# Hybrid decoder block on Trainium2: up quads of two token groups in turn, earlier loads of merge group 1, late u stores on ScalarE's queue

## The chip, the cores and the metric

The kernel runs on the 8 cores of one Trainium2 chip. Each core works on its own 4096 tokens, with no exchange between cores. A core has TensorE (matrix products; PE in the profile), VectorE (DVE), ScalarE (ACT), GpSimd (POOL) and SyncE (SP), which here only starts DMA transfers. DMA transfers can be started by SyncE, ScalarE and GpSimd (SPq, ACTq and POOLq in the profile). The metric is the device time of one execution in microseconds, that of the slowest core.

## The reference

One layer: projections, retention, sliding-window attention, a gated merge of the two, and an MLP with squared ReLU. The part that the change touches is the last four lines:

```python
h = rmsnorm(x, pre_mix_norm[l])
proj = h @ w_in[l]
...
y_r = ret @ w_ret_out[l]
y_s = swa @ w_swa_out[l]
merged = jax.nn.sigmoid(gate_r) * y_r + jax.nn.sigmoid(gate_s) * y_s
x = x + rmsnorm(merged @ w_out[l], post_mix_norm[l])
h = rmsnorm(x, pre_mlp_norm[l])
u = jnp.square(jax.nn.relu(h @ w_up[l]))
x = x + rmsnorm(u @ w_down[l], post_mlp_norm[l])
```

The model width is 1024, u has 4096 columns. Matrices go to TensorE in bf16.

## The kernel before

Every engine has its instruction order written out by hand, and semaphores order the engines among each other. A core works in five stages: a prefix that computes the retention state of the tokens before its own; a first stage (projection, retention, attention) over 32 chunks of 128 tokens; the merge over 16 groups of 256 tokens (`pe_second` and its like); up (`pe_up`); and down (`pe_down`).

*Merge.* Group g reads `xTg[g % 2]` (rows of h, transposed), `retTg[g % 2]` and `swaTg[g % 2]`, all stored to DRAM by the first stage and loaded back, the last two with a transposing DMA (`sp_group_x`, `sp_group_ret`, `sp_group_swa`). Group 0 is loaded while the first stage still runs; its first part stands among the last chunk's matmuls. The loads of group 1 stand in `sp_second`, behind waits for all stores of the first stage:

```python
        for i in range(2):
            sp.wait_ge(st_ret[i], 16 * (NT // 2))
            sp.wait_ge(st_swa[i], 16 * (NT // 2))
        loads(1)
```

These buffers lie over tiles of the first stage (`gpre`, `xin`, `xs`, `bias`, `sg` and others), whose last use decides when a load may start. In the first stage SyncE also issues the transposes `PTs<-P` of the attention weights, which TensorE needs for the window output (L713).

*Up.* The product of h and `w_up` is made by Strassen's scheme, seven products in place of eight. The work is cut into 64 quads: quad n has token group g (512 tokens, 8 groups) and weight block q (8 blocks, `wu[q]`, 1792 KB each). Seven products of 8 matmuls make a quad; they read `hT[g % 2]` (h of the group, transposed, from DRAM) and the five sums `hb[g % 2]`, which VectorE makes from hT (`dve_sums`). ScalarE copies the first product (`ud`, L1592), takes the ReLU of the four results, and squares two of them into `uo[n % 3]` (L1606); GpSimd squares the other two. SyncE stores `uo` to DRAM as `u_s`, in two pieces of 256 KB, and a square of quad n waits until the store of quad n - 3 has landed. Before the stage, `wu` 0 and 1 are loaded by SyncE during the merge, and 2 to 7 by ScalarE at its end (`load_wu`, L1455).

*Down.* Again Strassen's scheme, over 16 groups of 256 tokens: products 4, 5, 1, 2, 3, 7, 6 in this order, with weights `wv[p]` (two halves of 1 MB each, `sp_wv`, L1854), the u rows `uT[g % 2]` (2 MB, `sp_u`) and sums of them `uc` (`dve_u_sums`). Weights and `uT` are loaded in the last 11 quads of up, over buffers of up that are no longer read. The add that prepares product 7 (L1981) writes over buffers of the up stage and so waits until all u stores have landed.

## Time and profile before

| | |
|---|---|
| runs | 2016.11, 2017.6 and 2282.14 us, median 2017.6 us |
| profiled execution | 2022.72 us; span of its slowest core (core 2) 2021.2 us, of the eight cores 2010.1 to 2021.2 |
| busy share of the span | PE 96%, PE weight loads 68%, DVE 59%, ACT 41%, POOL 39% |
| DMA | 368 MB, mean 182 GB/s; SyncE's queue 331 MB, GpSimd's 22.6 MB, ScalarE's 11.0 MB |
| chain that ended last | PE 78%, DMA 9%, DVE 4%, ACT 3% |
| stages on core 2, about | merge from 694, up from 1199, down from 1611 us |

The run of 2282.14 us was disturbed and is not used. The page of the profile shows one execution on its slowest core: how long each engine was busy, which wait ended each idle time, and the chain of work that ended last. In a timeline row, "x32" means 32 instructions that follow each other without a gap, and the bracket behind a row tells how long the engine had been idle before it and what it waited for. ScalarE's and SyncE's DMA rows tell how long issuing took, not the transfer.

### The profile page before, as it was taken

How to read it: one execution, taken by the hardware profiler on the slowest of the kernel's cores; microseconds unless marked ns; L12 is line 12 of the kernel's file. 1: busy time of each engine (PE TensorE's matmuls, PEld its weight loads, DVE VectorE, ACT ScalarE, POOL GpSimd, SP SyncE). 2: the span in 40 equal slices, each digit the busy share in tenths (PEclk: the TensorE clock that was granted, in tenths of full speed). 3: DMA queues.
4: the chain of work that ended last, by engine and by line, in shares of the span. 5: the costliest groups of instructions: out<-in, count | busy, mean ns of one | idle time of the engine just before them, and what ended most of it. 6: DMA issues, size and time to landing. Idle time of an engine off the chain costs nothing.

```text
span 2021.2 us, 49579 instructions; the slowest of 8 cores (2010.1 to 2021.2 us)
## 1 busy us (share of the span) xinstructions
PE 1935.6 (96%) x16298; PEld 1371.8 (68%) x16428; DVE 1184.2 (59%) x2283; ACT 836.5 (41%) x1820; POOL 787.2 (39%) x1008
## 2 busy tenths in 40 slices
PE   6998999999999989999999998999999989999997
PEld 3556666677777777787877877888888734444443
DVE  4875777777887534444444455666666645555553
ACT  4544555555555423233232335666666501111111
POOL 4303544444442335455522222666663312222221
PEclk9999999999999999999999999999999999999999
DMA  9958998988879896876556355565655865444441
GB/s 170 206 97 178 185 209 185 211 194 213 194 171 162 152 234 176 253 217 188 150 140 171 115 165 207 167 187 183 189 186 169 293 265 184 170 167 177 167 173 68
DMA packets 343578, 368.00 MB, mean 182 GB/s; under 512 B 214816, under 2 KB 269216, under 8 KB 338464
## 3 DMA queue, kind: packets, MB, share of 16 engines
q1 hardware_dynamic: 327168, 331.26, 57.9%
q0 software_dynamic: 15296, 22.55, 8.1%
q10 hardware_dynamic: 864, 11.01, 1.6%
q8 instruction: 138, 2.26, 0.5%
q14 instruction: 112, 0.92, 0.2%
HBM read 210.87 MB, written 125.83 MB: 167 GB/s over the span
## 4 chain that ended last, share of the span: by engine, by line
PE 78%; DMA 9%; DVE 4%; issue 4%; ACT 3%; SPq 1%; POOL 1%; DVEq 0%; ACTq 0%; POOLq 0%
PE bank L1872 18%; PE bank L1541 12%; PE bank L1200 10%; PE bank L594 10%; PE bank L1193 8%; PE bank L588 7%; PE bank L1255 5%; DMA PTs<-P 3%; DMA u_s<-uo 3%; PE bank L396 2%; PE bank L406 2%; DMA xb<-xprev 1%; ACT P L817 1%; PE bank L713 1%; DVE uf L1684 1%
## 5 line engine op out<-in xcount | busy, mean ns | idle before, releaser
L1541 PE MATMUL bank<-hb,wu 128*128 128x256 bf16 x2560 | 304.0, 274 | 14.1 <-ACT u L1619 9.1
L1872 PE MATMUL bank<-wv,uc 128*128 128x512 bf16 x1255 | 281.6, 381 | 9.1 <-DVE f L1981 7.8
L1541 PEld LDWEIGHTS bank<-hb,wu 128*128 128x128 bf16 x2560 | 249.5, 98 | 48.1 <-issue 17.9
L594 PE MATMUL bank<-winA,xT 128*128 128x512 bf16 (+1 forms) x1225 | 243.3, 345 | 3.3
L1200 PE MATMUL bank<-xTg,wg 128*128 128x256 bf16 x2048 | 235.9, 274 | 3.5 <-DMA xTg<-xT_s 3.3
L1872 PEld LDWEIGHTS bank<-wv,uc 128*128 128x128 bf16 x1280 | 125.6, 98 | 160.4 <-issue 10.6
L1200 PEld LDWEIGHTS bank<-xTg,wg 128*128 128x128 bf16 x2048 | 200.8, 98 | 31.3 <-issue 3.9
L588 PE MATMUL bank<-xT,winA 128*128 128x128 bf16 x3336 | 202.4, 219 | 0.0
L588 PEld LDWEIGHTS bank<-xT,winA 128*128 128x128 bf16 x3336 | 189.2, 98 | 7.4
L594 PEld LDWEIGHTS bank<-winA,xT 128*128 128x128 bf16 x1288 | 113.9, 98 | 107.1 <-issue 0.6
L1403 POOL TENSOR_TENSOR mT<-t,t 128x512 bf16<-128x512 f32 x64 | 81.3, 1270 | 201.5 <-DVE t L1364 201.5
L1541 PE MATMUL bank<-hT,wu 128*128 128x256 bf16 x1024 | 133.1, 273 | 0.6 <-ACT ud L1592 0.6
L2014 POOL TENSOR_TENSOR dss<-dss 128x1 f32<-128x1 f32 x32 | 11.5, 360 | 306.0 <-ACT junk L1917 306.0
L1193 PE MATMUL bank<-retTg,wro 128*128 128x256 bf16 x1024 | 123.8, 275 | 2.2 <-DMA swaTg<-swa_s 2.2
L817 ACT ACTIVATE P<-bank,nm 128x256 bf16<-128x256 f32 x256 | 105.4, 470 | 46.6 <-DVE nm L911 43.8
L1737 POOL TENSOR_TENSOR uo<-u 128x512 bf16<-128x512 f32 x64 | 67.5, 1055 | 145.2 <-ACT u L1596 144.9
L1872 PE MATMUL bank<-wv,uT 128*128 128x512 bf16 x501 | 116.1, 382 | 0.7 <-issue 0.2
L1361 DVE TENSOR_TENSOR t<-bank,sgr 128x512 f32<-128x512 f32 x64 | 44.2, 691 | 121.7 <-PE bank L1193 121.7
L1917 ACT ACTIVATE junk<-bank 128x512 bf16<-128x512 f32 x32 | 19.1, 597 | 224.0 <-DVE y L1988 192.0
L1255 PE MATMUL bank<-wo,mT 128*128 128x512 bf16 x496 | 109.8, 379 | 2.0 <-POOL mT L1403 1.1
L1193 PEld LDWEIGHTS bank<-retTg,wro 128*128 128x128 bf16 x1024 | 100.9, 99 | 14.7 <-issue 2.4
L1541 PEld LDWEIGHTS bank<-hT,wu 128*128 128x128 bf16 x1024 | 100.3, 98 | 13.2 <-issue 1.4
(139 smaller groups left out, 3308.7 us busy)
## 6 DMA issues: line engine op xcount, KB each, us to landing
u_s<-uo SPq DMA_DIRECT2D x128, 256.0 KB, 3.5
uT<-u_s SPq DMA_DIRECT2D x16, 2048.0 KB, 7.9
xin<-x SPq DMA_DIRECT2D x32, 512.0 KB, 5.7
xres<-x SPq DMA_DIRECT2D x32, 512.0 KB, 5.0
out<-xres SPq DMA_DIRECT2D x32, 512.0 KB, 2.8
cx<-out SPq DMA_DIRECT2D x16, 1024.0 KB, 5.6
out<-cx SPq DMA_DIRECT2D x32, 512.0 KB, 2.7
wv<-wv_s SPq DMA_DIRECT2D x14, 1024.0 KB, 15.9
```

The source lines that it names most:

```text
L396: ins = pe.matmul(bank[2 + i % 2][:], lhsT=pxT[i % 2][:, k, :], rhs=wk[:, k, :], start=(k == 0), stop=(k == 7))
L588: ins = pe.matmul(bank[b][:, t * 128:(t + 1) * 128], lhsT=lhs(k), rhs=xT[c % 3][:, k, :], start=(k == 0), stop=(k == 7))
L594: ins = pe.matmul(bank[b][:, off:off + n], lhsT=xT[c % 3][:, k, :], rhs=winA[:, k, c0:c0 + n], start=(k == 0), stop=(k == 7))
L817: ins = act.activation(out=P[:, half, g * 2 + r, :], in_=bank[(6 if half == 0 else 4) + g][:, r * 256:(r + 1) * 256], func=AF.Exp, scale=- ...
L1193: ins = pe.matmul(bank[b][:, t * 256:(t + 1) * 256], lhsT=w[:, k, c0 + t * 128:c0 + (t + 1) * 128], rhs=src[:, k, :], start=(k == 0), stop ...
L1200: ins = pe.matmul(bank[b][:, t * 256:(t + 1) * 256].rearrange("p (c t) -> p c t", c=2), lhsT=wg[:, k, c0 + t * 128:c0 + (t + 1) * 128], rh ...
L1255: ins = pe.matmul(bank[4 + 2 * cc + ct][:], lhsT=mT[g % 2][:, dt, cc * 128:(cc + 1) * 128], rhs=wo[:, dt, ct * 512:(ct + 1) * 512], start= ...
L1361: dve.tensor_tensor(out=t1[n % 2][:], in0=bank[2][:], in1=sgr[n % 2][:], op=ALU.mult).then_inc(ve_t1, 1)
L1403: pool.tensor_tensor(out=mT[g % 2][:, 2 * j:2 * j + 2, :].rearrange("p k t -> p (k t)"), in0=t1[n % 2][:], in1=t2[n % 2][:], op=ALU.add).t ...
L1541: ins = pe.matmul(bank[b][:, t * 256:(t + 1) * 256], lhsT=wu[q][:, p - 1, k, t * 128:(t + 1) * 128], rhs=rhs(k), start=(first and t == 0 a ...
L1737: pool.tensor_tensor(out=uo[n % 3][:, k, k, :], in0=src[n % 2][:], in1=src[n % 2][:], op=ALU.mult).then_inc(po_q, 1)
L1872: ins = pe.matmul(bank[b][:], lhsT=lhs(k // 2, k % 2), rhs=wv[p][k // 8][:, k % 8, :], start=(first and k == 0), stop=(k == 15), skip_grou ...
```

## The change

Five things are done at once.

1. Merge buffers are placed anew, so that those of group 1 lie over tiles that are dead earlier. SyncE loads xTg and swaTg of group 1 after those of group 0, in chunk 30, and retTg of group 1 in chunk 31, ahead of the last ret and swa stores; `loads(1)` is gone from `sp_second`.
2. The order of the up quads is a table `quads`. It begins (0,0), (0,1), (1,0), (1,1), then blocks 2 to 7 of group 0, then of group 1; groups 2 to 5 are as before; at the end come blocks 0 to 4 of group 6, of group 7, and then blocks 5, 6 and 7, each for group 6 and group 7. All that was indexed by `divmod(n, 8)` goes by the table: `hT` loads, hb sums (`hb_at`; three of group 0 are moved into the last merge groups, `last` tells when a buffer is free), and stores.
3. `wu` 6 and 7 are loaded by ScalarE after quads 2 and 4 instead of at the end of the merge.
4. The u stores of quads 52 to 63 are issued by ScalarE at the end of the next quad (`u_store`), the others by SyncE as before.
5. `uT` 0 and the down weights get other places, and are issued at other quads, one quad earlier for `uT`, and in another order for products 6 and 7.

```diff
@@ -210,16 +211,15 @@
 
 
     sb.off = bw
-    xTg, retTg, swaTg = [], [], []
-    for i in range(2):
-        xTg.append(sb([128, 2, 8, 128], BF16, "xTg"))
-        retTg.append(sb([128, 8, 256], BF16, "retTg"))
-        swaTg.append(sb([128, 4, 256], BF16, "swaTg"))
-        if i == 0:
-            sgr = sb.ring(2, [128, 512], F32, "sgr")
-            sgs = sb.ring(2, [128, 512], F32, "sgs")
+    xTg, retTg, swaTg = [sb([128, 2, 8, 128], BF16, "xTg")], [sb([128, 8, 256], BF16, "retTg")], []
+    swaTg.append(sb([128, 4, 256], BF16, "swaTg"))
+    xTg.append(sb([128, 2, 8, 128], BF16, "xTg"))
+    swaTg.append(sb([128, 4, 256], BF16, "swaTg"))
+    retTg.append(sb([128, 8, 256], BF16, "retTg"))
     t1 = sb.ring(2, [128, 512], F32, "t1")
     t2 = sb.ring(2, [128, 512], F32, "t2")
+    sgr = sb.ring(2, [128, 512], F32, "sgr")
+    sgs = sb.ring(2, [128, 512], F32, "sgs")
     gpm = sb([128, D], F32, "gpm")
     btmp = sb([128, 2, 512], F32, "btmp")
     xres = sb.ring(2, [128, D], F32, "xres")
@@ -270,9 +270,9 @@
     def kb(n):
         return base + 1024 * n
 
-    uT = [sb.at(o, [128, 8, 2, 2, 256], BF16, "uT") for o in (kb(36), kb(142))]
+    uT = [sb.at(o, [128, 8, 2, 2, 256], BF16, "uT") for o in (kb(0), kb(142))]
     wv = {p: [sb.at(kb(o), [128, 8, 512], BF16, "wv%d" % p) for o in oo] for p, oo in (
-        (4, (56, 190)), (5, (0, 8)), (1, (16, 74)), (2, (82, 90)), (3, (98, 106)), (7, (114, 122)), (6, (130, 28)))}
+        (4, (56, 190)), (5, (16, 74)), (1, (82, 90)), (2, (98, 106)), (3, (114, 122)), (7, (130, 28)), (6, (36, 44)))}
     uc = {p: c2k(kb(o)) for p, o in ((5, 24), (1, 52), (2, 64), (7, 68), (6, 138))}
     yd = [f512(kb(72)), f512(kb(198))]
     yf = [f512(kb(186)), f512(kb(188))]
@@ -343,6 +343,13 @@
 
 
     NQ = 64
+    quads = [(0, 0), (0, 1), (1, 0), (1, 1)] + [(g, q) for g in (0, 1) for q in range(2, 8)]
+    quads += [(g, q) for g in range(2, 6) for q in range(8)]
+    quads += [(g, q) for g in (6, 7) for q in range(5)] + [(g, q) for q in range(5, 8) for g in (6, 7)]
+    last = {g: max(n for n in range(NQ) if quads[n][0] == g) for g in range(8)}
+    hb_at = {0: ((1, 3), (1, 4)), 13: ((2, 0), (2, 1)), 14: ((2, 2), (2, 3)), 15: ((2, 4),),
+             50: ((7, 0),), 51: ((7, 1), (7, 2)), 52: ((7, 3), (7, 4))}
+    hb_at.update({8 * g - 5 + v: ((g, v),) for g in range(3, 7) for v in range(5)})
     pe_at, r_at, q_at = {}, {}, {}
     for n in range(NQ):
         for m, p in ((n, 4), (n, 5), (n - 1, 6), (n, 1), (n, 2), (n, 3), (n, 7)):
@@ -1157,6 +1164,9 @@
             probs(c, 1)
             if c + 1 < NT:
                 keys(c + 1)
+            else:
+                sp.wait_ge(ve_mx, 8 * NT)
+                sp_group_ret(sp, 1)
             if c == 0:
                 sp.wait_ge(ve_mx, 8)
                 sp.dma_start(out=bias[:], in_=c_bias_d[:, :].rearrange("p (h k) -> p h k", h=8)).then_inc(ld_bias, 16)
@@ -1185,6 +1195,13 @@
             if c == NT - 2:
                 sp_group_ret(sp, 0)
                 sp_group_swa(sp, 0)
+                sp.wait_ge(st_xT[2], 16)
+                sp.wait_ge(st_xT[0], 32)
+                for i in range(2):
+                    sp.wait_ge(st_ret[i], 32)
+                    sp.wait_ge(st_swa[i], 32)
+                sp_group_x(sp, 1)
+                sp_group_swa(sp, 1)
 
 
     def pe_fill(pe, b, w, c0, kk, src, done):
@@ -1276,10 +1293,8 @@
 
     def act_second(act):
         act.wait_ge(ac_gs, 4 * NT)
-        act.wait_ge(ve_xs, NT + 1)
-        act.wait_ge(pe_ms, 2 * NT)
-        for i in range(3):
-            act.wait_ge(ld_xT[i], xT_at(NT - 3 + (i - NT) % 3))
+        act.wait_ge(pe_o, 2 * NT)
+        act.wait_ge(ld_kd[(NT - 1) % 2], 16 * (NT // 2))
 
         def merge(g, j):
             n = 4 * g + j
@@ -1323,8 +1338,7 @@
         load_wu(act, 3)
         load_wu(act, 4)
         out(NG - 1)
-        for q in range(5, 8):
-            load_wu(act, q)
+        load_wu(act, 5)
 
     def dve_h(dve, c):
         dve.wait_ge(po_crs, c + 1)
@@ -1375,6 +1389,8 @@
             merge(g, 2)
             if g >= 1:
                 dve_h(dve, 2 * g - 2)
+            if g >= NG - 3:
+                dve_sums(dve, 0, g - (NG - 3))
             merge(g, 3)
             if g >= 1:
                 dve_h(dve, 2 * g - 1)
@@ -1489,7 +1505,6 @@
         for i in range(2):
             sp.wait_ge(st_ret[i], 16 * (NT // 2))
             sp.wait_ge(st_swa[i], 16 * (NT // 2))
-        loads(1)
         sp.wait_ge(pe_pv, 2 * NT)
         sp.wait_ge(ve_sw, 2 * NT)
         sp.dma_start(out=gpm[:], in_=g_pm_d[0:1, :].partition_broadcast(128)).then_inc(ld_gb, 16)
...
@@ -1583,6 +1598,17 @@
             product(n, 7, a + 2, False, lambda k: x[:, 4, k, :])
         sum6(NQ - 1)
 
+    def u_store(e, n):
+        g, q = quads[n]
+        e.wait_ge(ac_q, 2 * n + 1)
+        e.wait_ge(po_q, q_at[n, 11])
+        e.dma_start(out=u_d[2 * g][:, q, :], in_=uo[n % 3][:, 0].rearrange("p i f -> p (i f)")
+                    ).then_inc(st_u[n % 3], 16)
+        e.wait_ge(ac_q, 2 * n + 2)
+        e.wait_ge(po_q, q_at[n, 22])
+        e.dma_start(out=u_d[2 * g + 1][:, q, :], in_=uo[n % 3][:, 1].rearrange("p i f -> p (i f)")
+                    ).then_inc(st_u[n % 3], 16)
+
     def act_up(act):
 
         def first(n):
@@ -1633,8 +1659,13 @@
             relu12(n)
             if n == 0 or n == 1:
                 act_x1(act, NT - 2 + n)
+            if n == 2 or n == 4:
+                load_wu(act, 5 + n // 2)
+            if n > NU:
+                u_store(act, n - 1)
         relu11(NQ - 1)
         relu22(NQ - 1)
+        u_store(act, NQ - 1)
 
     def dve_sums(dve, g, v):
 
@@ -1645,7 +1676,7 @@
         if v == 0:
             dve.wait_ge(ld_hT[g % 2], 16 * (g // 2 + 1))
             if g >= 2:
-                dve.wait_ge(pe_m, pe_at[8 * (g - 1) - 1, 6])
+                dve.wait_ge(pe_m, pe_at[last[g - 2], 6])
         dve.tensor_tensor(out=hb[g % 2][:, v], in0=a, in1=b, op=op).then_inc(ve_hb, 1)
 
     def dve_u_sums(dve, g, p):
@@ -1705,18 +1736,19 @@
 
         dve.wait_ge(st_wp, 16 * (NSF + NSM))
         dve.wait_ge(st_x1[0], 16 * (NT // 4))
-        for v in range(5):
+        for v in range(3, 5):
             dve_sums(dve, 0, v)
+        for v in range(3):
+            dve_sums(dve, 1, v)
         dve_post(dve, NT - 2)
         for n in range(NQ):
-            g, q = divmod(n, 8)
             sub5(n)
             if n >= 1:
                 out22(n - 1)
             add1(n)
             sub21(n)
-            if 3 <= q and g + 1 < 8:
-                dve_sums(dve, g + 1, q - 3)
+            for g, v in hb_at.get(n, ()):
+                dve_sums(dve, g, v)
             if n == 0:
                 dve_post(dve, NT - 1)
             if n == 1 or n == 2:
@@ -1782,25 +1814,17 @@
     def sp_up(sp):
 
         def store(n):
-            g, q = divmod(n, 8)
-            sp.wait_ge(ac_q, 2 * n + 1)
-            sp.wait_ge(po_q, q_at[n, 11])
-            sp.dma_start(out=u_d[2 * g][:, q, :], in_=uo[n % 3][:, 0].rearrange("p i f -> p (i f)")
-                         ).then_inc(st_u[n % 3], 16)
-            sp.wait_ge(ac_q, 2 * n + 2)
-            sp.wait_ge(po_q, q_at[n, 22])
-            sp.dma_start(out=u_d[2 * g + 1][:, q, :], in_=uo[n % 3][:, 1].rearrange("p i f -> p (i f)")
-                         ).then_inc(st_u[n % 3], 16)
+            u_store(sp, n)
 
         for n in range(NQ):
-            g, q = divmod(n, 8)
-            if n >= 1:
+            if 1 <= n <= NU:
                 store(n - 1)
             if n == 2 or n == 3:
                 sp_h_store(sp, NT - 4 + n)
-            if q == 0 and 1 <= g < 7:
-                sp.wait_ge(pe_m, pe_at[8 * g - 1, 6])
-                sp_hT(sp, g + 1)
+            for g in range(6):
+                if n == last[g] + 1:
+                    sp.wait_ge(pe_m, pe_at[last[g], 6])
+                    sp_hT(sp, g + 2)
             s, r = divmod(n - 8, 4)
             s += NSF + NSM
             if r == 0 and NSF + NSM < s <= 32:
@@ -1816,36 +1840,35 @@
                 sp.wait_ge(st_wp, 16 * 32)
                 sp_wv(sp, 4, 0)
                 sp_wv(sp, 4, 1)
-            if n == NQ - 8:
-                sp.wait_ge(pe_m, pe_at[NQ - 9, 6])
+            if n == 55:
+                sp.wait_ge(pe_m, pe_at[54, 6])
                 sp_u(sp, 0)
-            if n == NQ - 6:
-                sp.wait_ge(pe_m, pe_at[NQ - 7, 6])
                 sp_wv(sp, 5, 0)
+            if n == 56:
+                sp.wait_ge(pe_m, pe_at[55, 6])
                 sp_wv(sp, 5, 1)
+            if n == 57:
+                sp.wait_ge(pe_m, pe_at[56, 6])
                 sp_wv(sp, 1, 0)
-            if n == NQ - 5:
-                sp.wait_ge(pe_m, pe_at[NQ - 6, 6])
                 sp_wv(sp, 1, 1)
-            if n == NQ - 4:
-                sp.wait_ge(pe_m, pe_at[NQ - 5, 6])
+            if n == 58:
+                sp.wait_ge(pe_m, pe_at[57, 6])
                 sp_wv(sp, 2, 0)
                 sp_wv(sp, 2, 1)
-            if n == NQ - 3:
-                sp.wait_ge(pe_m, pe_at[NQ - 4, 6])
+            if n == 60:
+                sp.wait_ge(pe_m, pe_at[59, 6])
                 sp_wv(sp, 3, 0)
                 sp_wv(sp, 3, 1)
-            if n == NQ - 2:
-                sp.wait_ge(pe_m, pe_at[NQ - 3, 6])
+            if n == 62:
+                sp.wait_ge(pe_m, pe_at[61, 6])
                 sp_wv(sp, 7, 0)
-                sp_wv(sp, 7, 1)
-            if n == NQ - 1:
-                sp.wait_ge(pe_m, pe_at[NQ - 2, 6])
+            if n == 63:
+                sp.wait_ge(pe_m, pe_at[62, 6])
                 sp_wv(sp, 6, 0)
+                sp_wv(sp, 6, 1)
         sp.wait_ge(pe_m, pe_at[NQ - 1, 6])
-        sp_wv(sp, 6, 1)
+        sp_wv(sp, 7, 1)
         sp_u(sp, 1)
-        store(NQ - 1)
         for i in range(3):
             sp.wait_ge(st_u[i], u_at(i, len(range(i, NQ, 3))))
         sp_cx(sp, 0)
```

SyncE at the hand-over from projection to merge, before, from the swa store of chunk 30 on (`PTs` are the attention transposes of chunk 31, the last; `xTg_114`, `retTg_115`, `swaTg_116` belong to group 0, `xTg_121`, `retTg_122`, `swaTg_123` to group 1):

```order
L1172 DMA swa_s<-swa_80_123 128x512
L1084 DMA_TRANSPOSE retTg_115_158<-ret_s 128x8x256
L1087 DMA_TRANSPOSE swaTg_116_159<-swa_s 128x4x256
L1139 DMA_TRANSPOSE PTs_77_120<-P_76_119 128x8x128 x2
L1170 DMA ret_s<-ret_79_122 128x1024
L1172 DMA swa_s<-swa_81_124 128x512
L1475 DMA xres_145_188<-x 128x1024
L1080 DMA xTg_121_164<-xT_s 128x1024 x2
L1084 DMA_TRANSPOSE retTg_122_165<-ret_s 128x8x256
L1087 DMA_TRANSPOSE swaTg_123_166<-swa_s 128x4x256
L1495 DMA gpm_128_171<-post_mix_norm 128x1024
```

The same place now (group 1 is `xTg_117`, `retTg_119`, `swaTg_118`):

```order
L1182 DMA swa_s<-swa_80_123 128x512
L1091 DMA_TRANSPOSE retTg_115_158<-ret_s 128x8x256
L1094 DMA_TRANSPOSE swaTg_116_159<-swa_s 128x4x256
L1087 DMA xTg_117_160<-xT_s 128x1024 x2
L1094 DMA_TRANSPOSE swaTg_118_161<-swa_s 128x4x256
L1146 DMA_TRANSPOSE PTs_77_120<-P_76_119 128x8x128 x2
L1091 DMA_TRANSPOSE retTg_119_162<-ret_s 128x8x256
L1180 DMA ret_s<-ret_79_122 128x1024
L1182 DMA swa_s<-swa_81_124 128x512
L1491 DMA xres_145_188<-x 128x1024
L1510 DMA gpm_128_171<-post_mix_norm 128x1024
```

The three loads of group 1 stood behind the last ret and swa stores; now two stand ahead of the last `PTs` transposes and one right behind them.

ScalarE in the last up quads, before, from the copy of quad 53 to that of quad 54:

```order
L1592 COPY ud_157_200<-bank3 128x512
L1596 ACTIVATE u11_160_203<-u11_160_203 128x512
L1600 ACTIVATE uf_158_201<-uf_158_201 128x512
L1612 ACTIVATE u21_163_206<-bank3 128x512
L1606 ACTIVATE uo_167_210<-u21_163_206 128x512
L1619 ACTIVATE u12_165_208<-bank4 128x512
L1606 ACTIVATE uo_167_210<-u12_165_208 128x512
L1592 COPY ud_156_199<-bank0 128x512
```

And now:

```order
L1618 COPY ud_157_200<-bank3 128x512
L1622 ACTIVATE u11_160_203<-u11_160_203 128x512
L1626 ACTIVATE uf_158_201<-uf_158_201 128x512
L1638 ACTIVATE u21_163_206<-bank3 128x512
L1632 ACTIVATE uo_167_210<-u21_163_206 128x512
L1645 ACTIVATE u12_165_208<-bank4 128x512
L1632 ACTIVATE uo_167_210<-u12_165_208 128x512
L1605 DMA u_s<-uo_166_209 128x1024
L1609 DMA u_s<-uo_166_209 128x1024
L1618 COPY ud_156_199<-bank0 128x512
```

The two stores of quad 52 (`uo_166`) stand between the last square of quad 53 and the copy of quad 54; the same follows in each quad to the end.

SyncE at the end of up, before, from the weights of product 7 to the first load of down (`uT_170` is that of group 1; quad 62 is stored from `uo_167`, quad 63 from `uo_155`):

```order
L1854 DMA wv7_181_224<-wv_s 128x4096
L1854 DMA wv7_182_225<-wv_s 128x4096
L1788 DMA u_s<-uo_167_210 128x1024
L1792 DMA u_s<-uo_167_210 128x1024
L1854 DMA wv6_183_226<-wv_s 128x4096
L1854 DMA wv6_184_227<-wv_s 128x4096
L1858 DMA uT_170_213<-u_s 128x8192
L1788 DMA u_s<-uo_155_198 128x1024
L1792 DMA u_s<-uo_155_198 128x1024
L1862 DMA cx_194_237<-out 128x2x1024
```

And now, from the weights of product 3:

```order
L1877 DMA wv3_179_222<-wv_s 128x4096
L1877 DMA wv3_180_223<-wv_s 128x4096
L1877 DMA wv7_181_224<-wv_s 128x4096
L1877 DMA wv6_183_226<-wv_s 128x4096
L1877 DMA wv6_184_227<-wv_s 128x4096
L1877 DMA wv7_182_225<-wv_s 128x4096
L1881 DMA uT_170_213<-u_s 128x8192
L1885 DMA cx_194_237<-out 128x2x1024
```

No u store is left between the loads, the last half of product 6 has changed places with that of product 7, and the stores of the last quad no longer stand behind `uT_170`.

## Rows read from the trace of the kernel before

**Rows 1.** List of cores: span and mean granted TensorE clock.

```profile
core 2: 2021.2 us, clock 0.991
...
core 7: 2019.4 us, clock 0.992
```

**Rows 2.** Timeline of TensorE (PE), core 2, start of the merge: start us, us, operation.

```profile
692.43 0.64 PE L713 MATMUL bank<-vs,PTs 128*128 128x65 bf16 x16 [1.30 <-DMA PTs<-P]
...
715.09 5.32 PE L1200 MATMUL bank<-xTg,wg 128*128 128x256 bf16 x32 [3.29 <-DMA xTg<-xT_s]
...
722.58 3.47 PE L1193 MATMUL bank<-retTg,wro 128*128 128x256 bf16 x16 [2.17 <-DMA swaTg<-swa_s]
```

**Rows 3.** Timeline of TensorE, core 7, the three hand-overs.

```profile
715.31 3.65 PE L1200 MATMUL bank<-xTg,wg 128*128 128x256 bf16 x32 [2.72 <-DMA xTg<-xT_s]
...
720.68 1.91 PE L1193 MATMUL bank<-retTg,wro 128*128 128x256 bf16 x16 [1.72 <-DMA swaTg<-swa_s]
...
1232.20 3.57 PE L1541 MATMUL bank<-hb,wu 128*128 128x256 bf16 x16 [8.54 <-ACT u L1619]
...
1607.44 1.03 PE L1541 MATMUL bank<-hb,wu 128*128 128x256 bf16 x8 [1.27 <-ACT u L1619]
...
1635.35 8.70 PE L1872 MATMUL bank<-wv,uc 128*128 128x512 bf16 x32 [9.61 <-DVE f L1981]
```

**Rows 4.** Timeline of SyncE's DMA queue (SPq), core 2, start of the merge.

```profile
683.43 1.30 SPq L1087 DMA_TRANSPOSE swaTg<-swa_s  x1
...
686.92 3.45 SPq L1139 DMA_TRANSPOSE PTs<-P  x2
...
705.94 8.78 SPq L1084 DMA_TRANSPOSE retTg<-ret_s  x1
```

**Rows 5.** Windows, core 2: length, busy of PE, PEld, DVE, ACT, POOL, clock, DMA, GB/s.

```profile
700.00:730.00 30.00, 24.49 (x179) 18.83 (x178) 4.59 (x7) 4.27 (x8) 5.07 (x4) 0.89 1.02 194
```

**Rows 6.** Tile wo, core 2: issue ns min/median/max, first and last start; landing.

```profile
L1436 POOL DMA_DIRECT2D wo<-w_out x8: 537/574/620, 693.0 to 696.8; - x8
...
DMA to landing us min/median/max: 5.5/12.2/18.0
```

**Rows 7.** Timeline, core 2, merge to up: ScalarE's DMA queue (ACTq) and PE.

```profile
1199.65 0.94 ACTq L1455 DMA_DIRECT2D wu<-wu_s  x2
...
1233.54 3.57 PE L1541 MATMUL bank<-hb,wu 128*128 128x256 bf16 x16 [6.34 <-ACT u L1619]
```

**Rows 8.** Chain of waits, core 2: start us, us, what.

```profile
1212.45 19.75 DMA u_s<-uo
...
1613.64 22.01 DMA u_s<-uo
```

**Rows 9.** Tile wu, window 1190 to 1215, core 2: ScalarE's loads.

```profile
L1455 ACTq DMA_DIRECT2D wu<-wu_s x6: 327/452/710, 1191.3 to 1200.6; - x6
...
DMA to landing us min/median/max: 8.7/21.9/31.4
```

**Rows 10.** Timeline, core 2, up to down: SPq and PE.

```profile
1606.62 4.21 SPq L1854 DMA_DIRECT2D wv<-wv_s  x2
...
1609.18 1.24 PE L1541 MATMUL bank<-hb,wu 128*128 128x256 bf16 x8 [2.80 <-ACT u L1619]
...
1610.65 4.71 PE L1872 MATMUL bank<-wv,uT 128*128 128x512 bf16 x15 [0.22 <-issue]
...
1615.19 10.52 PE L1872 MATMUL bank<-wv,uc 128*128 128x512 bf16 x47
...
1636.94 8.86 PE L1872 MATMUL bank<-wv,uc 128*128 128x512 bf16 x31 [7.77 <-DVE f L1981]
```

**Rows 11.** Timeline of ScalarE (ACT), core 2, inside the up stage.

```profile
1440.91 0.57 ACT L1592 COPY ud<-bank 128x512 f32<-128x512 f32 x1
...
1446.48 0.63 ACT L1606 ACTIVATE uo<-u 128x512 bf16<-128x512 f32 x1
...
1447.02 0.57 ACT L1592 COPY ud<-bank 128x512 f32<-128x512 f32 x1
```

More of the change, by code:

```diff
@@ L19 @@
 NSF, NSM = 13, 9
+NU = 52
 def _consts(first_half):
@@ L1537, in product @@
         def product(n, p, b, first, rhs):
-            q = n % 8
+            q = quads[n][1]
             for t in range(2):
@@ L1547, in sum6 @@
             pe.wait_ge(ac_r, r_at[n, 12])
-            x = hb[n // 8 % 2]
+            x = hb[quads[n][0] % 2]
             product(n, 6, 3 * (n % 2) + 1, False, lambda k: x[:, 3, k, :])
         for n in range(NQ):
-            g, q = divmod(n, 8)
+            g, q = quads[n]
             a = 3 * (n % 2)
@@ L1584, in pe_up @@
         sum6(NQ - 1)
+    def u_store(e, n):
+        g, q = quads[n]
+        e.wait_ge(ac_q, 2 * n + 1)
[6 more added lines that the diff above has]
+                    ).then_inc(st_u[n % 3], 16)
     def act_up(act):
```

1 line of the change is left out of this document (removed).

## The prediction

> **What bounds the kernel now.** I read the list of cores first, then TensorE's waits and its timeline at the three places where one stage hands over to the next, then the chain of waits and the timelines of SyncE and ScalarE there. The profiled execution took 2022.7 us, 1.5 us more than the span of its slowest core, 2021.2 us [rows 1]; the median of the three runs is 2017.6 us, 5.1 us less, so what the trace gives as a difference is taken off the median unscaled. TensorE is busy 96% of the span, and the change touches neither its matmuls nor their number. The sum is therefore made of what it idles at the hand-overs, and of what its clock costs after each such idle time.
>
> *Projection to merge.* The matmuls of the second merge group wait 3.29 us for xTg and 2.17 us for swaTg [rows 2]. SyncE issues xTg just ahead of 705.94 and is then held 8.78 us by retTg, with swaTg behind it [rows 4]; it does all this only after the ret and swa rows of the last chunk have landed. The reader should then compare durations: 32 matmuls take 5.32 us on core 2 and 3.65 on core 7, where the clock stayed up, and 16 take 3.47 against 1.91 [rows 2, 3]. The granted clock of 700 to 730 us on core 2 is 0.89 (part of it at 1.2 GHz instead of 2.4), behind that idle time [rows 5]. Together 3.29 + 2.17 + 1.67 + 1.56 = 8.7 us.
>
> *Merge to up.* The u store issued at 1212.45 lands 19.75 us later, at 1232.2 [rows 8]. ScalarE must wait for it, since its squares of quad 3 write the same `uo` buffer, and TensorE waits 6.34 us for ScalarE [rows 7]; its next 16 matmuls take 3.57 instead of 1.91 us. Together 8.0 us.
>
> *Up to down.* TensorE waits 2.80 us for ScalarE at 1609.18, again behind a u store, and 7.77 us at 1636.94 for a VectorE add that may write only when every u store has landed [rows 10]. The last store, issued at 1613.64, takes 22.01 us [rows 8]: the last down weights and `uT` of group 1 stand ahead of it in SyncE's queue. By the 10.52 us for 47 matmuls (0.224 each) the 15 lose 1.35 us and the 31 lose 1.92, and the first eight lose 0.21 [rows 3, 10]. Together 2.80 + 7.77 + 3.48 = 14.1 us.
>
> All three: 30.8 us on core 2. Core 7 is only 1.8 us shorter [rows 1] and loses less: 2.72 + 1.72 = 4.4 us at the merge, 8.54 + 1.66 = 10.2 at up, and 1.27 + 9.61 + 1.54 = 12.4 at down [rows 3], in all 27.0. So it is the core that will be last.
>
> **The change part by part.**
>
> *Loads of merge group 1.* They move ahead of the last chunk's stores, 15 us and more before now. Group 1 is wanted at 711.8 (715.09 less 3.29). Its retTg starts behind the last PTs, near 690.4 (686.92 + 3.45), and even if it holds the queue for 8.78 us as now, it has 12 us left [rows 4]. So both waits go, and the slow matmuls with them. Three things are next. First, xTg and swaTg of group 1 (1.30 us of issue for swaTg, and at most as much for xTg) now stand ahead of the last PTs transposes. SyncE was free from 684.73 to 686.92 [rows 4], so the issue hardly moves, but their packets are in the way, and TensorE waits for that PTs already, 1.30 us [rows 2]. Between nothing and 3 us (both issues, 2.6, and a little more); I take 1.0, nearer the lower end because of the free time. Second, `wo`: its eight loads are issued up to 696.8 and take at most 18.0 us [rows 6], so they are there by 715, and the first matmul that wants them moves from 726.65 to about 718. The gains and up-weight parts that SyncE now issues from 716 on compete from 705. Between 0 and 3 us; I take 0.5, for 3 us of margin stand. Third, the stores of the last ret and swa rows go out behind a transpose, some 5 us later, and what follows them has more slack than that: nothing.
>
> *Up quads in pairs at the start.* Quads 0 to 3 use weights 0 and 1 for two token groups, so wu 2 is wanted 12 us later and four weights are loaded at the hand-over instead of six. The six are issued from 1191.3 to 1200.6 and the last takes 31.4 us, to 1232.0 [rows 9], 41 us after the first. With two thirds of the bytes the queues are empty near 1220, and the store of quad 0 lands with that, before 1225.9 (1232.2 less 6.34), where it begins to hurt. Gain 8.0 us (core 7: 10.2). wu 6 and wu 7 go out after quads 2 and 4 and are wanted 27 and 20 us later, alone in their queue: nothing waits for them. They cost ScalarE's time: two DMA instructions took 0.94 us [rows 7], and ScalarE is already what these quads wait for. I take 0.8 for both, 0 as the other end. Two hb sums stand in quad 0 ahead of the residual work of VectorE, 1.2 us, of which its idle time hides all but 0.2.
>
> *Group boundaries.* At each new group TensorE waits briefly for the last hb sum. That wait goes for group 1, and doubles for group 7, where two sums stand in quad 52: zero. hT of group 7 is wanted 12 us after its issue instead of 18. retTg, a load of the same kind, held its queue for 8.78 us [rows 4], so it is there; if it were 3 us late, TensorE would lose as much.
>
> *The last u stores on ScalarE.* Twenty-two stores, two after each of quads 53 to 63, no longer stand behind 1 MB weight loads. Gain 14.1 us (core 7: 12.4). The price: ScalarE has no spare time here. A square starts at 1446.48 and the copy of the next quad at 1447.02, with no idle time between, and from copy to copy are 6.11 us [rows 11], which is also TensorE's time for a quad. The copy feeds a chain of VectorE subtractions and ends in ScalarE's own next squares, so what is put in between lengthens every quad. A pair of DMA instructions takes 0.94 us and starts with the square, which hides 0.54. That leaves 0.4, and 0.45 with the extra semaphore waits. Ten quads; the first 0.45 us and the pause at group 7 swallow 1.0 in all. So 10 x 0.45 - 1.0 = 3.5 us. Lower bound 0 (all in the shadow of the square), upper bound 10 x 0.94 = 9.4.
>
> Against this move stands a rule of the Trainium skill (DMA: Bandwidth & Descriptors, "Issuing engines are not separate DMA queues"): DMAs of all engines share the same 16 DMA engines, and a second issuer saves only issue time. By that rule alone the third hand-over would keep its waits. That is my second rival; the trace bears it out in part, since the 19.75 us are on SyncE's queue while the big loads were on ScalarE's [rows 7, 8].
>
> *Down weights re-placed.* They go where buffers die earlier, so they are issued from quad 55 on and in smaller lots. Behind quad 63 stand one weight half and `uT` 1, as now, but the half is of product 7, wanted 17 us later. Zero in itself; it would cost if that half landed after 1625.
>
> **Sum.** The costs are 1.0 + 0.5 + 0.8 + 0.2 + 3.5 = 6.0 us. Core 2: 30.8 - 6.0 = 24.8, span 1996.4. Core 7: 27.0 - 6.0 = 21.0, from 2019.4 to 1998.4. The slowest core gains 2021.2 - 1998.4 = 22.8 us. Median: 2017.6 - 22.8 = 1994.8, so **1995 us**.
>
> **Rivals.**
> 1. *ScalarE's stores are free.* 3.5 us come back: 1991. For: the square runs on while its queue goes ahead. Against: 0.94 is more than 0.54. Chance 0.15.
> 2. *The late stores stay late.* The 2 KB pieces of a store take turns with 8 and 16 KB pieces of the loads. Core 7 keeps its 12.4 us, less the 2 us that earlier weight loads give: 1994.8 + 10.4 = 2005. For: the 19.75 us. Against: ahead of that store stood 1 MB of residual rows in its own queue, and at 1613.64 all the load traffic. Chance 0.17.
> 3. *ScalarE is held at the issue* (the slower side). SyncE was held 4.21 us by two issues while its queue was full [rows 10]. Were ScalarE held so after ten quads, that costs 10 x (4.21 - 0.54) - 1.0 = 35.7 us instead of 3.5: 1991.3 + 35.7 = 2027. From a hold of 3.3 us a pair the kernel is slower than before. Against: ScalarE's queue carries only the small stores. Chance 0.04.
> 4. *The early loads do not help.* If PTs costs 3 us and `wo` 3 us, 4.5 more are lost: 1999. Chance 0.04 outside my forecast. The order of issue is fixed by the code, so that the loads and stores do not move is excluded.
>
> My forecast has 0.60. **Range** 1987 to 2007: below, no cost at all (core 7 at 1992.4, a gain of 28.8, 1988.8) and 1.5 us of scatter, as the two near runs show; above, the second rival and 2 us. About 2% (40 us) is what a measurement of this kernel can tell from no change, more than all the waits named: faster by over 2% has 0.02, slower by over 2% (2058) 0.01, within 2% 0.97.
>
> **What the profile after would show.** No wait of TensorE for xTg or swaTg, and 700 to 730 us at full clock; a PTs wait of 1.3 to 4 us near 692. No wait for ScalarE near 1225. In quads 54 to 63, copy to copy on ScalarE 6.5 to 6.6 us instead of 6.11: the step I am least sure of. No wait for VectorE's add in the first down group. The prediction is wrong if a u store on ScalarE's queue takes over 10 us to land, or a pair of ScalarE's DMA instructions over 1.5 us.

## The result and the profile after

The changed kernel took 2002.7 us in the median of five runs beside 2017.1 us for the kernel before. The ratio is 0.9922, with an interval of 0.991 to 0.9934: 15.7 us faster, a real gain, though within the 2% that count as no change. The forecast was 1995 us in a range of 1987 to 2007. Some executions have one die at a lower clock and are longer by up to 18%; the times of the experiments below are medians without them, and the changed kernel's is 2001.8 us by that count.

The first view of the profile after is again the list of cores: the core, its span, its granted clock.

```profile
core 2: 1994.9 us, clock 0.998
...
core 7: 2001.2 us, clock 0.996
```

Core 7 is last, as forecast, at 2001.2 us where 1998.4 was expected; core 2 has 1994.9 where 1996.4 was expected. Which core is last changes from one execution to the next (core 5 in two of four, core 7 in the other two), so that part of the forecast was luck. Core 7's own gain is 2019.4 - 2001.2 = 18.2 us against 21.0 in the sum. The rest of the distance to 1995 is no step of the kernel: the profiled execution of before lay 5.1 us above its median, and that of after is the median itself (2002.7).

**The merge.** TensorE of core 2 from the last PTs to the second group (start, duration, engine and line, instruction, operands, count, idle time before it and who ended it):

```profile
686.68 0.64 PE L720 MATMUL bank<-vs,PTs 128*128 128x65 bf16 x16 [2.41 <-DMA PTs<-P]
687.16 3.66 PE L1217 MATMUL bank<-xTg,wg 128*128 128x256 bf16 x32
...
705.50 3.66 PE L1217 MATMUL bank<-xTg,wg 128*128 128x256 bf16 x32
708.99 1.91 PE L1210 MATMUL bank<-retTg,wro 128*128 128x256 bf16 x16
710.74 1.04 PE L1210 MATMUL bank<-swaTg,wso 128*128 128x256 bf16 x8
712.43 6.85 PE L1272 MATMUL bank<-wo,mT 128*128 128x512 bf16 x31 [0.65 <-DMA wo<-w_out]
```

The waits of 3.29 us for xTg and 2.17 for swaTg are gone, and with them the slow matmuls: 32 take 3.66 us at 705.50 where they took 5.32 [rows 2]. The same core's windows of 700 to 730 us give a granted clock of 1.00 where it was 0.89 [rows 5] (columns: window, its length, busy time and count of each engine, clock, DMA share, GB/s):

```profile
700.00:730.00 30.00, 29.35 (x239) 23.24 (x239) 10.54 (x15) 8.73 (x19) 14.19 (x16) 1.00 1.03 248
```

The two costs named ahead are there too: the PTs wait rose from 1.30 [rows 2] to 2.41 us, and `wo` is 0.65 us late on this core.

The slow matmuls have not gone everywhere, they have moved. On cores 1, 4, 5 and 7 they now follow the longer PTs wait; core 7, whose granted clock from 690 to 700 us is 0.83:

```profile
692.31 1.04 PE L720 MATMUL bank<-vs,PTs 128*128 128x65 bf16 x16 [2.41 <-DMA PTs<-P]
693.16 4.77 PE L1217 MATMUL bank<-xTg,wg 128*128 128x256 bf16 x32
```

That is 1.04 for 0.64 us and 4.77 for 3.66: 1.5 us that the forecast does not have. On cores 3 and 6 TensorE also waits 2.40 and 2.28 us for GpSimd's mT at the first groups, which no core did before.

**The start of up.** TensorE of core 7, the two longest waits among the first quads:

```profile
1200.93 1.03 PE L1556 MATMUL bank<-hT,wu 128*128 128x256 bf16 x8 [0.64 <-ACT ud L1618]
...
1207.91 1.03 PE L1556 MATMUL bank<-hT,wu 128*128 128x256 bf16 x8 [0.33 <-ACT ud L1618]
...
1227.63 2.78 PE L1556 MATMUL bank<-hb,wu 128*128 128x256 bf16 x24
```

The 8.54 us and the slow 16 matmuls behind them [rows 3] have no successor.

**The last quads and down.** TensorE of core 7 again, from the start of quad 60 to the second product of down:

```profile
1573.36 1.91 PE L1556 MATMUL bank<-hb,wu 128*128 128x256 bf16 x16 [1.38 <-ACT u L1645]
...
1590.72 1.91 PE L1556 MATMUL bank<-hb,wu 128*128 128x256 bf16 x16 [0.15 <-DVE uf L1715]
...
1597.40 1.03 PE L1556 MATMUL bank<-hb,wu 128*128 128x256 bf16 x8 [0.15 <-DVE uf L1715]
1600.20 1.03 PE L1556 MATMUL bank<-hb,wu 128*128 128x256 bf16 x8 [1.76 <-ACT u L1645]
1601.07 3.62 PE L1895 MATMUL bank<-wv,uT 128*128 128x512 bf16 x16
1604.52 10.52 PE L1895 MATMUL bank<-wv,uc 128*128 128x512 bf16 x48
1614.88 3.62 PE L1895 MATMUL bank<-wv,uT 128*128 128x512 bf16 x16
1618.76 7.07 PE L1895 MATMUL bank<-wv,uc 128*128 128x512 bf16 x32 [0.26 <-issue]
```

The wait for VectorE's add (9.61 us on this core, [rows 3]) has become 0.26 us of nothing in particular, and all of the down matmuls run at full speed. In exchange every late quad lets TensorE wait 0.15 us for VectorE, and the quads stand 6.68 us apart (1590.72 to 1597.40), not 6.11. ScalarE shows where that comes from:

```profile
1586.12 0.58 ACT L1645 ACTIVATE u<-bank 128x512 f32<-128x512 f32 x1
1586.85 0.63 ACT L1632 ACTIVATE uo<-u 128x512 bf16<-128x512 f32 x1
1586.97 0.33 ACTq L1605 DMA_DIRECT2D u_s<-uo  x1
1587.44 0.34 ACTq L1609 DMA_DIRECT2D u_s<-uo  x1
1587.93 0.59 ACT L1618 COPY ud<-bank 128x512 f32<-128x512 f32 x1 [0.46 <-PE bank L1556]
...
1594.61 0.59 ACT L1618 COPY ud<-bank 128x512 f32<-128x512 f32 x1 [0.46 <-PE bank L1556]
```

From square to copy are 1.08 us (1586.85 to 1587.93), twice the 0.54 of before [rows 11]. The view names PE as the releaser of the copy, but PE had been done long before: the idle 0.46 us is the time in which ScalarE's queue, behind the square, issues two DMAs. This is the case where the named releaser has to be checked against the rows around it.

The chain of waits of core 7 adds a second cost (start, duration, what):

```profile
1545.13 12.01 DMA u_s<-uo
...
1559.08 12.94 DMA u_s<-uo
```

Two u stores on ScalarE's own queue take 12 and 13 us to land while `uT` 0 and down weights are loaded; ScalarE's squares wait for them, and TensorE behind these, 0.39 and 1.38 us.

By stages, core 7 of both executions, from starts of TensorE's rows (the merge from the last PTs matmuls to the last wait for mT; the first 48 quads from there; the late quads, 48 to 63, up to the first matmul with uT; down to the end of the span):

| stage of core 7 | before, us | after, us | change | expected |
|---|---|---|---|---|
| up to the last PTs | 693.25 | 692.31 | -0.9 | +1.0 |
| merge | 496.9 | 493.3 | -3.6 | -3.9 |
| up, first 48 quads | 317.1 | 305.7 | -11.4 | -9.2 |
| up, quads 48 to 63 | 101.0 | 109.7 | +8.7 | +2.2 |
| down | 411.1 | 400.1 | -11.0 | -11.2 |
| sum | | | -18.2 | -21.1 |

One row is far off, the fourth. Where the last PTs stand differs by up to 9 us between the cores of one execution (683.45 to 692.31 after), so a first row of 1 or 2 us says nothing, and the cost of the longer PTs wait (1.45 us on core 7) can't be seen in it.

### The profile page after: what moved, and what is told of

It is laid out like the page before. It is cut to its first block, busy times and chain, and to the rows that moved or that the text cites. A ratio compares the mean times of both kernels' runs of the same rounds, so it can differ in the third digit from the quotient of the medians.

```text
span 2001.2 us, 49713 instructions; the slowest of 8 cores (1991.5 to 2001.2 us)
## 1 busy us (share of the span) xinstructions
PE 1940.2 (97%) x16428; PEld 1366.1 (68%) x16428; DVE 1182.2 (59%) x2283; ACT 838.6 (42%) x1820; POOL 786.3 (39%) x1008
## 4 chain that ended last, share of the span: by engine, by line
PE 81%; DMA 6%; DVE 4%; issue 4%; ACT 3%; SPq 1%; POOL 0%; DVEq 0%; ACTq 0%; POOLq 0%
PE bank L1895 19%; PE bank L1556 12%; PE bank L1217 11%; PE bank L601 10%; PE bank L1210 8%; PE bank L595 7%; PE bank L1272 5%; DMA PTs<-P 2%; PE bank L403 2%; PE bank L413 2%; DMA xb<-xprev 1%; DMA u_s<-uo 1%; DVE uf L1715 1%; ACT P L824 1%; PE bank L720 1%
## 5 line engine op out<-in xcount | busy, mean ns | idle before, releaser
L1556 PE MATMUL bank<-hb,wu 128*128 128x256 bf16 x2560 | 303.7, 272 | 10.7 <-DVE hb L1680 4.6
L601 PE MATMUL bank<-winA,xT 128*128 128x512 bf16 (+1 forms) x1288 | 247.7, 347 | 1.3 <-issue 1.3
L1707 DVE TENSOR_TENSOR ud<-ud,bank 128x512 f32<-128x512 f32 x64 | 44.0, 687 | 115.4 <-ACT ud L1618 95.1
L918 DVE CUSTOM_DVE_ANT_0 bank<-bank,bias,nsink 128x256 f32<-128x256 f32 x256 | 108.7, 487 | 1.6 <-PE bank L691 1.5
```

Of the source, the lines that this page charges most:

```text
L601: ins = pe.matmul(bank[b][:, off:off + n], lhsT=xT[c % 3][:, k, :], rhs=winA[:, k, c0:c0 + n], start=(k == 0), stop=(k == 7))
L918: dve.tensor_tensor_reduce(out=s, in0=s, in1=bias[:, h, :], scale=1.0, scalar=nsink[:, h:h + 1], op0=ALU.add, op1=ALU.min, accum_out=nm[c ...
L1556: ins = pe.matmul(bank[b][:, t * 256:(t + 1) * 256], lhsT=wu[q][:, p - 1, k, t * 128:(t + 1) * 128], rhs=rhs(k), start=(first and t == 0 a ...
```

## The experiments

The theory after the result: the three hand-overs gave about what was forecast, and the late stores cost far more than forecast, because the pair of DMAs lies whole in the loop that sets the quad's time. Three rivals: the late quads are slow for another reason that came with the change, the weight loads of down that now start at quad 55; the stores on ScalarE are paid back in down, so that nothing is to be had there; and the gain at the start of up comes from the pairing itself.

**All u stores back on SyncE.**

```diff
-            if n > NU:
-                u_store(act, n - 1)
...
-        u_store(act, NQ - 1)
...
-            if 1 <= n <= NU:
+            if n >= 1:
                 store(n - 1)
```

> The changed kernel with all u stores back on SyncE; quads in pairs, early weight loads and places stay as changed. Theory (ScalarE's DMA instructions lie in the loop that sets a quad's time): quads 54 to 63 take 6.11 us instead of 6.68, 5.7 us gained, but the stores stand behind weight loads again, so TensorE waits for ScalarE's square and for VectorE's add in the first down group, 5 to 11 us together. Time 2000 to 2008 us, likeliest 2004. Rival (a ScalarE store costs nothing itself, only its late landing does): the waits for landing grow and nothing is gained, 2008 to 2012 us.

Measured: 1999.8 us, just below the expected range; ratio 0.9917 [0.9901, 0.9932], by the ratio the same as the change. The late quads fell back to 101.6 to 102.5 us on every core and down rose to 402.3 to 406.0 (before the change 410.3 to 414.2, with it 399.7 to 400.8). TensorE of core 5 at the second product of down:

```profile
1608.87 3.62 PE L1893 MATMUL bank<-wv,uT 128*128 128x512 bf16 x16
1615.09 7.07 PE L1893 MATMUL bank<-wv,uc 128*128 128x512 bf16 x32 [2.61 <-DVE f L2002]
```

So the weight loads are not what slows the late quads (the first rival falls), and of the wait for the add of 7.8 to 11.8 us before only 2.4 to 3.9 us are left: the rest went through the re-placed and re-ordered loads alone. On the mean of the cores down took 412.2 us before, takes 404.1 here and 400.0 in the change, so 8.1 of the 12.1 us need no store on ScalarE. The landing of the last store shows it, core 7 of before and of this version (from the chains of waits):

```profile
1611.89 22.18 DMA u_s<-uo
```

```profile
1591.61 15.44 DMA u_s<-uo
```

What all of ScalarE's stores buy in down (4 us on the mean) is less than the 8 us that they cost before it.

**The same stores in the shadow of other work.** The first of a pair goes behind the first relu of the quad, the second behind the second; both tiles are ready by then.

```diff
             act.activation(out=u21[n % 2][:], in_=bank[3 * (n % 2)][:], func=AF.Relu).then_inc(ac_r, 1)
+            if n > NU:
+                u_store1(act, n - 1)
             square(n, 21, u21, 0, 1)
...
             act.activation(out=u12[n % 2][:], in_=bank[3 * (n % 2) + 1][:], func=AF.Relu).then_inc(ac_r, 1)
+            if n > NU:
+                u_store2(act, n - 1)
             square(n, 12, u12, 1, 0)
```

> The changed kernel with the two late u stores of a quad issued by ScalarE not after its last square, but one between the first ReLU and its square and one between the second ReLU and its square, where ScalarE's queue waits for the ReLU's completion anyway (0.75 us from start to start). Theory: the pair then costs nothing, quads 54 to 63 fall from 6.68 to 6.11 to 6.2 us and the last wait of 1.76 us shrinks: 2002.7 - 6.5 = 1996 us. Rival (the late quads are slow because stores land late): the stores are issued at nearly the same time, so the time stays at 2002 to 2003 us.

Measured: 2000.1 us, ratio 0.9914 [0.99, 0.9928]: 1.7 us below the change where 6.5 was expected, and not clear of the noise. The late quads, however, fell to 102.6 to 106.9 us, 6 us less on the mean, so this experiment is read by its stages. ScalarE of core 6:

```profile
1577.34 0.60 ACT L1649 ACTIVATE u<-bank 128x512 f32<-128x512 f32 x1 [0.82 <-DVE uf L1734]
1577.46 0.33 ACTq L1613 DMA_DIRECT2D u_s<-uo  x1
1578.08 0.63 ACT L1643 ACTIVATE uo<-u 128x512 bf16<-128x512 f32 x1
1578.35 0.33 ACTq L1620 DMA_DIRECT2D u_s<-uo  x1
...
1579.34 0.63 ACT L1643 ACTIVATE uo<-u 128x512 bf16<-128x512 f32 x1
1579.88 0.57 ACT L1629 COPY ud<-bank 128x512 f32<-128x512 f32 x1
```

From square to copy are 0.54 us again (1579.34 to 1579.88): the same two instructions cost nothing where ScalarE waits for its own relu anyway. What is left of the late quads' cost is the landing of the stores. The waits for ScalarE on core 7, whose late quads took 106.9 us:

```profile
1553.35 1.91 PE L1556 MATMUL bank<-hb,wu 128*128 128x256 bf16 x16 [0.85 <-ACT u L1658]
...
1561.63 1.91 PE L1556 MATMUL bank<-hb,wu 128*128 128x256 bf16 x16 [2.02 <-ACT u L1658]
...
1569.77 1.91 PE L1556 MATMUL bank<-hb,wu 128*128 128x256 bf16 x16 [1.86 <-ACT u L1658]
```

Down stays at 400 us (399.4 to 400.8). Core 6 had 102.6 us in the late quads, core 7 106.9: the issue of the stores costs the same everywhere, their landing does not.

**More stores on ScalarE.**

```diff
-NU = 52
+NU = 32
```

> The changed kernel with ScalarE's u stores beginning after quad 32 instead of quad 52: twenty more quads, in a stretch with little other DMA traffic. Theory: each costs 0.57 us, so 11.4 us more, 2014 us. Rival (only landing under load traffic costs): no change, 2003 us.

Measured: 2013.6 us, ratio 0.9976 [0.9954, 0.9998], 11.8 us more than the change by the medians and 10.9 by the ratios. Twenty more pairs at 0.56 us each would be 11.2: the price per quad by a second way. The quads are 6.67 us apart long before any down weight is loaded, which again speaks against the first rival:

```profile
1403.92 1.91 PE L1556 MATMUL bank<-hb,wu 128*128 128x256 bf16 x16 [0.15 <-DVE uf L1715]
...
1410.59 1.91 PE L1556 MATMUL bank<-hb,wu 128*128 128x256 bf16 x16 [0.15 <-DVE uf L1715]
```

**Loads of merge group 1 in their old place.**

```diff
-                sp_group_x(sp, 1)
-                sp_group_swa(sp, 1)
...
             sp.wait_ge(st_swa[i], 16 * (NT // 2))
+        loads(1)
```

> The changed kernel with the loads of merge group 1 back in their old place behind the stores of the last chunk; the buffers stay at their new places. Theory: TensorE waits again 2.7 to 3.3 us for xTg and 0 to 2.2 us for swaTg, with slow matmuls behind on the cores that wait longest, and the wait for the last PTs falls from 2.4 to 1.3 us: 3 to 7 us slower, 2007 us. Rival (the early loads cost as much as they give, through the PTs and the wo weights): 2002 to 2004 us.

Measured: 2004.6 us, ratio 0.9943 [0.9925, 0.996], slower than the change by 2.8 us by the medians and 4.2 by the ratios; the intervals overlap, so the time alone does not decide between the theory and the rival. The stages do. Core 7:

```profile
686.77 0.64 PE L720 MATMUL bank<-vs,PTs 128*128 128x65 bf16 x16 [1.33 <-DMA PTs<-P]
...
709.90 5.18 PE L1207 MATMUL bank<-xTg,wg 128*128 128x256 bf16 x32 [4.15 <-DMA xTg<-xT_s]
```

The PTs wait is back at 1.33 us, and the wait for xTg and the slow matmuls are back (on seven of the eight cores; those behind the PTs are gone). On the mean of the cores the merge takes 3.5 us longer and the PTs wait is 1.7 us shorter, which leaves 1.8 us for the whole move.

**Only quad 63's stores on ScalarE.** The last store is the one that stands behind the last loads in SyncE's queue; the eleven pairs before it were taken to buy nothing.

```diff
-NU = 52
+NU = 63
```

> The changed kernel with only the very last u store (quad 63) on ScalarE and the others on SyncE. Theory (the ScalarE stores cost more than they give, and only the last one gives): from group 7's first quad to down 101.6 to 102.5 us as with all stores on SyncE instead of 110, and the down stage 400 us as in the changed kernel instead of 404: 7.5 to 8 us less than the changed kernel, 1995 us. Rival (the stores of quads 52 to 62 also need the second queue): waits for landing in quads 56 to 62 appear, 2000 us or more.

Measured: 1998.4 us, ratio 0.9897 [0.9867, 0.9927]: 3.4 us below the change by the medians, 5.0 by the ratios, where 7.5 to 8 was expected. The cores' mean span did fall by 7.5 us (1997.7 to 1990.2); why the slowest core gains less stays open. Late quads 101.6 to 103.8 us, down 399.7 to 403.7 (mean 401.1). Nearly both gains are kept at once, so the second rival falls: the loss in the late quads was avoidable. A wait for the add of up to 2.13 us is left on six cores, on core 3

```profile
1612.96 7.07 PE L1895 MATMUL bank<-wv,uc 128*128 128x512 bf16 x32 [1.48 <-DVE f L2004]
```

**And the hb sums one quad and more ahead.** On top of the last version.

```diff
-    hb_at.update({8 * g - 5 + v: ((g, v),) for g in range(3, 7) for v in range(5)})
+    for g in range(2, 7):
+        hb_at.update({8 * g - 4: ((g, 0), (g, 1)), 8 * g - 3: ((g, 2), (g, 3)), 8 * g - 2: ((g, 4),)})
```

> The kernel before this one (only the last u store on ScalarE), and the five hb sums of a group are made in quads 4, 5 and 6 of the group ahead (two, two, one) instead of one each in quads 3 to 7. Theory: TensorE's six waits for hb (0.5 to 1.1 us, 4.6 us in all) go, since the last sum is ready a quad early, and the second sum of a quad fits into VectorE's idle time: 4 us less, 1991 us. Rival (the second sum delays VectorE's chain and TensorE waits for that instead): no change.

Measured: 1994.7 us, ratio 0.988 [0.9839, 0.992], the fastest of all and 3.7 us below the one before, for 4 expected, though its interval covers that one. All of up is 3.7 us shorter on the mean of the cores. Among the waits of TensorE, the one for the hb sum is gone on every core, which in the change's trace stood among the largest. First the change, core 7, then this version, core 5 (total us, times, longest):

```profile
PE bank L1556 <- DVE hb L1680: 4.6, 6, 1.1
```

```profile
PE bank L730 <- DVE ret L936: 3.5, 11, 0.4
PE bank L1272 <- POOL mT L1419: 1.1, 1, 1.1
```

**Group 1 loaded only behind the last PTs.** On top of that version.

```diff
                 sp.wait_ge(ve_mx, 8 * NT)
+                ...
+                sp_group_x(sp, 1)
+                sp_group_swa(sp, 1)
                 sp_group_ret(sp, 1)
```

> As the one before, and all loads of merge group 1 are issued right behind the last PTs transposes instead of two of them ahead of these. Theory (the packets of these two loads delay PTs): the last PTs wait of TensorE falls from 2.4 to 5.2 us back to 0.8 to 1.3 us, and the matmuls behind keep their speed: 2 us less, 1989 us; no wait for xTg or swaTg comes back. Rival (the PTs wait has another cause, say the wro and wso loads): no change.

Measured: 2000.6 us, ratio 0.9914 [0.9883, 0.9945]: 5.9 us more than the version before instead of 2 less. The PTs wait is back at 0.9 to 1.35 us as expected, so the two loads ahead of PTs are what lengthens it. But TensorE now waits for retTg on six cores (3.3 to 5.6 us) and for `wo` on cores 1, 3, 5 and 7 (6.1 to 10.7 us). Core 5:

```profile
691.25 0.64 PE L720 MATMUL bank<-vs,PTs 128*128 128x65 bf16 x16 [1.32 <-DMA PTs<-P]
...
717.36 1.91 PE L1210 MATMUL bank<-retTg,wro 128*128 128x256 bf16 x16 [3.64 <-DMA retTg<-ret_s]
...
730.89 9.51 PE L1272 MATMUL bank<-wo,mT 128*128 128x512 bf16 x32 [10.74 <-DMA wo<-w_out]
```

On this core `wo` is issued by GpSimd at nearly the same moment as before, 691.8 to 695.6, and takes up to 34.9 us to land; on the same core of the change it was issued from 692.4 to 696.2 and took up to 21.2. The theory was right on PTs and missed what stood next to it; on core 4 `wo` landed within 15.0 us and nothing waited, and why the cores differ stays open.

**wu 6 and 7 loaded at the hand-over again, the quads still in pairs.**

```diff
-        load_wu(act, 5)
+        for q in range(5, 8):
+            load_wu(act, q)
...
-            if n == 2 or n == 4:
-                load_wu(act, 5 + n // 2)
```

> The changed kernel with up weights 6 and 7 loaded at the end of the merge again, as before the change; the quads stay in pairs. Theory (what helps is the two loads fewer in the queues when the first u stores are issued, not that a weight is wanted later): TensorE waits again 5 to 8 us for ScalarE in quad 3, and from the last merge matmuls to group 2 it takes 114 us or more instead of 106: 2010 us. Rival (the pairing of quads is what helps): 2003 us.

Measured: 2013.7 us for 2010 expected, ratio 0.9979 [0.996, 0.9998]. The first 16 quads take 113.6 to 116.1 us where the change has 106.2 and the kernel before 114.7 to 117.6, and the wait is back on core 7:

```profile
1227.11 3.57 PE L1557 MATMUL bank<-hb,wu 128*128 128x256 bf16 x16 [6.96 <-ACT u L1646]
```

The u store of quad 0 takes 20.4 us to land again, where no u store before 1230 us takes over 10.3 on this core of the change:

```profile
1205.39 20.38 DMA u_s<-uo
```

The pairing alone gives about 1 us of 10 (the third rival falls). It makes it possible to load two weights later, and with these out of the way the u store of quad 0 lands in time.

## Why the prediction was right, and which step failed

*Merge to up: right in mechanism, a little small in size.* -11.4 us for -9.2 on core 7. The 1.0 taken for two weight issues and two hb sums did not show (the longest wait there is 0.64 us), and the waits for hb of groups 1 and 6 shrank by 0.65 and 0.40. The experiment on wu 6 and 7 brings back the wait that was said to go.

*Projection to merge: right mechanism, one term missing.* The waits for xTg and swaTg went, and come back when the loads are put back. PTs was given 1.0 us; its wait rose by 1.1 us on core 2, 1.45 on core 7 and 3.4 on core 1, 1.8 on the mean, past the upper bound of 3 once. The sum has no clock term for it, though it counts one behind the long waits of before: on core 7 the matmuls behind PTs lost 1.5 us more. That the merge still came out at -3.6 for -3.9 is in part luck: core 7 did not pay the 0.5 for `wo`, and a wait of 0.20 us for `sgr` of before is gone. The net worth of the move is nearer 2 us than the 2.9 of core 7's sum. The slack for `wo` was right but thin: with 3 us of margin counted, 10 were lost once all group 1 loads were issued behind the PTs.

*Up to down: right in size, wrong in what earns it.* -11.0 us on core 7 for -11.2. But the prediction gives the whole gain to the stores on ScalarE and puts the re-placed down weights at "zero in itself" (2 us in its second rival). With every store back on SyncE core 7's down still takes 404.4 us, 6.7 less than before, 8.1 on the mean: the larger part belongs to the loads. The stores on ScalarE account for the other 4 us of the mean; part of these may come from the late quads themselves, which take 8 us longer and so leave the loads more time. The runs do not separate the two.

*The step that failed: "10 x 0.45 - 1.0 = 3.5 us" for the stores on ScalarE.* The late quads cost +8.7 us instead of +2.2. In parts: (a) a pair costs 0.57 us a quad on core 7, for 0.45: the first DMA starts 0.12 us behind the square, the two take 0.81 to the end of the second, and the copy comes 0.15 behind that (1587.44 + 0.34 to 1587.93), in all 1.08 us where 0.94 had been taken. In four of the ten quads the second DMA took 0.47 to 0.55 us to issue instead of 0.34, so the ten together cost 6.2 us. (The stores that changed engine are twenty-four, two of each of quads 52 to 63, not twenty-two; ten pairs lie in the loop either way.) (b) Landing: 0.39 + 1.38 us of waits of TensorE for squares that waited for stores on ScalarE's queue, for zero. (c) The last wait for ScalarE grew from 1.27 [rows 3] to 1.76 us, for a gain of 1.27. (d) The wait for hb at group 7 grew from 0.78 to 1.09 us, for zero. Together 6.2 + 1.8 + 0.5 + 0.3 = 8.8 beside 8.7 measured, so nothing was swallowed: the 1.0 taken off was wrong. The bounds of 0 to 9.4 held the cost; the value chosen was too near the lower one. From copy to copy are 6.68 us, outside the 6.5 to 6.6 named ahead.

*The signal named ahead.* "A u store on ScalarE's queue takes over 10 us to land" came true, at 12.0 and 12.9 us, so by the prediction's own sign this step was wrong; yet it cost only 1.8 us. That is because `uo` has three buffers: a store may take two quads before anyone waits: issued at 1545.13, it would have been in time until 1556.7 (1557.22 less the 0.52 us that ScalarE sat idle). The signal should have been that reach, 11.6 us, and the price of what goes beyond it.

*The rivals.* The first (stores free) falls with the 0.57 us; it is what the shadow version then came near to. The second (late stores stay late) is half right: the stores still took 12 us beside the loads and cost 1.8 us ahead of down, and what took the wait out of down was mostly not the other queue. It took the gain of the re-placed loads for 2 us where they gave 6.7 on core 7. The Trainium skill's rule on it (DMA: Bandwidth & Descriptors, "Issuing engines are not separate DMA queues") says that another issuer saves only issue time. The runs bear it out in the main. They show a smaller effect beyond it: with only quad 63's stores on ScalarE, issued at the same moment as on SyncE (1591.77 and 1591.61 us on core 7), the last one took 14.69 us to land instead of 15.44,

```profile
1591.77 14.69 DMA u_s<-uo
```

and on the mean of the cores TensorE's wait for the add fell from 3.1 to 1.1 us and down by 3.0. That this is because the store no longer stands behind `uT` and a weight half in SyncE's queue is argued, not shown. The third (ScalarE held) did not occur: no DMA issue of ScalarE in the late quads lasted over 0.55 us on core 7.

*The distance from 1994.8 to 2002.7.* From the sum, 2.8 us on the slowest core. The other 5.1 are the conversion: a profiled execution 5.1 us above the median for before, none for after. By the ratio of the runs the gain is 15.7 us, by core 7 of the two profiles 18.2, by the slowest cores 20.0; the choice of the two executions alone moves the answer by 4 us.

## What to carry to other kernels

An engine that sets the pace of a loop pays for every DMA it issues, so put the issue where that engine waits for itself (behind an operation whose result it needs), or move only the one transfer whose lateness hurts. A transfer that is early is not free either: count what is in flight beside it, and compare its landing time with the time from its issue to the instruction that writes the buffer again (here 11.6 us with three buffers and a period of 6.68, because the store goes out a quad late). When several things are changed at one place, undo them one by one before giving the gain to one of them. And when a reordering works, test whether it is the order or what the order allows (here a later load) that pays.
